# State space stage of a hybrid decoder: foreign chunks summed in PSUM, decay exponents from split bf16 parts

## The edit

The 15 chunks ahead get a pass of their own. The decay from each of their tokens to the end of chunk 14 is computed at once for all 15 (`wgtf`), each chunk's inputs are weighted with it, and four matmuls a chunk add into four PSUM banks from chunk 0 to 14; `H` is copied out at the end. Within the same pass the sums of the own chunks are made, and the cumulative sum `acs` and `log(dt) - acs` are turned to heads by tokens and split into three bf16 parts each (`acs3`, `lda3`). For an own chunk the exponent of 4 heads is then six bf16 matmuls into one bank: the causal mask as -1e30, the source part and the target part spread by `hsel`. As dt is within the exponent, `xdt` and the masked product `CBm` go, and the inputs are used unscaled. GpSimd's `Dm` goes. The scaling of `p_yo` by `eacs` moves from one VectorE operation to eight of ScalarE, `p_cb` is copied by ScalarE, `p_yd` has two banks, and the norm of the chunk before is taken in four steps.

```diff
+    hs = np.zeros((128, 32, 128), np.float32)
+    for h in range(32):
+        hs[[h, 64 + h, 96 + h], h, :] = 1.0
+    c["hsel"] = hs.reshape(128, 4096)
+    c["negm"] = np.tile(np.where(k[:, None] > k[None, :], np.float32(-1e30), np.float32(0.0)), (1, 4)).astype(np.float32)
...
+                eacs = sb(es, "eacs", [128, NOT, 32])
+                wgt = sb(es, "wgt", [128, NOT, 32])
+                cdec = sb(es, "cdec", [128, NOT, 32])
+                hsel = sb(es, "hsel", [128, 4096], BF16)
+                neg = sb(es, "neg", [128, 512], BF16)
+                acs3 = sb(es, "acs3", [128, NOT * 128], BF16)
+                lda3 = sb(es, "lda3", [128, NOT * 128], BF16)
...
+                    xsb = sbs(esa, 4, "xsbf", [128, 2560], BF16)
+                    xw = sbs(esa, 2, "xwf", [128, 2048], BF16)
...
+                    parts = [(OT0, 9), (OT0 + 9, 8)]
+                    turns = [(4 * i, min(4, NOT - 4 * i)) for i in range(5)]
+                    own_after = {1: 0, 3: 1}
+                    turn_after = {5: 0, 7: 1, 9: 2, 11: 3, 13: 4}
...
+                    @blk.gpsimd
+                    def _(pool):
+                        pool.dma_start(out=hsel, in_=hsel_d).then_inc(*k_ld.up())
+                        pool.dma_start(out=neg, in_=negm_d).then_inc(*k_ld.up())
+                        own = dtAall[:, OT0:32, :]
+                        pool.tensor_copy(pos4, BL(own, 2, [128, NOT, 4, 32])).then_inc(*rep_d.up())
+                        pool.tensor_scalar(neg4, BL(own, 2, [128, NOT, 4, 32]), -1.0, 0.0, ALU.mult, ALU.add).then_inc(*rep_d.up())
+                        pool.wait_ge(*lnd_d.at(1))
+                        pool.tensor_copy(lnd4, BL(lnd, 2, [128, NOT, 4, 32])).then_inc(*rep_d.up())
+                        pool.wait_ge(*k_ld.at(2))
...
+                        def load(c):
+                            if c >= 4:
+                                sp.wait_ge(*st_mm.at(c - 3))
+                            sp.dma_start(out=xsb[c % 4], in_=XSB[c * 128:(c + 1) * 128, :]).then_inc(*xs_ld[c % 4].up())
...
+                        def sums(c0, n):
+                            pe.matmul(p_a[:, 0:32 * n], tri, flat(dtAall[:, c0:c0 + n, :]))
+                            pe.matmul(p_b[:, 0:32 * n], ones, flat(dtAall[:, c0:c0 + n, :])).then_inc(*sum_mm.up())
+
+                        def turn(i):
+                            j0, n = turns[i]
+                            if i == 0:
+                                pe.wait_ge(*rep_d.at(3))
+                            else:
+                                pe.wait_ge(*hi_d.at(2 * i))
+                                pe.wait_ge(*r1_d.at(2 * i))
+                            for q in range(n):
+                                m = pe.matmul(p_x[0][:, q * 128:(q + 1) * 128], pos4[:, j0 + q].rearrange("p r h -> p (r h)"), tri)
+                            m.then_inc(*x_mm.up())
+                            for q in range(n):
+                                pe.matmul(p_x[1][:, q * 128:(q + 1) * 128], lnd4[:, j0 + q].rearrange("p r h -> p (r h)"), identf, start=True, stop=False)
+                                m = pe.matmul(p_x[1][:, q * 128:(q + 1) * 128], neg4[:, j0 + q].rearrange("p r h -> p (r h)"), tri, start=False, stop=True)
+                            m.then_inc(*x_mm.up())
+
+                        sums(0, OT0)
+                        for c in range(OT0):
+                            pe.wait_ge(*xw_d.at(c + 1))
+                            for g in range(4):
+                                m = pe.matmul(p_h[g], xsb[c % 4][:, 2048 + g * 128:2048 + (g + 1) * 128], xw[c % 2][:, g * 512:(g + 1) * 512],
+                                              start=(c == 0), stop=(c == OT0 - 1))
+                            m.then_inc(*st_mm.up())
+                            if c == 0:
+                                sums(*parts[0])
+                            if c == 2:
+                                pe.wait_ge(*acs_d.at(1))
+                                pe.wait_ge(*dnd_d.at(1))
+                                pe.wait_ge(*dnd_e.at(3))
+                                sums(*parts[1])
+                            if c + 1 in turn_after:
+                                turn(turn_after[c + 1])
...
+                        def own_part(i):
+                            c0, n = parts[i]
+                            j = slice(c0 - OT0, c0 - OT0 + n)
+                            act.wait_ge(*sum_mm.at(i + 2))
+                            act.copy(flat(acs[:, j]), p_a[:, 0:32 * n]).then_inc(*acs_d.up())
+                            act.activation(flat(cdec[:, j]), p_b[:, 0:32 * n], AF.Exp).then_inc(*dnd_e.up())
+                            act.wait_ge(*acs_d.at(i + 1))
+                            act.activation(flat(eacs[:, j]), flat(acs[:, j]), AF.Exp).then_inc(*dnd_e.up())
+                            act.wait_ge(*dnd_d.at(i + 1))
+                            act.activation(flat(dnd[:, j]), flat(dnd[:, j]), AF.Exp).then_inc(*dnd_e.up())
+
+                        def split(i):
+                            j0, n = turns[i]
+                            cols, w = slice(j0 * 128, (j0 + n) * 128), n * 128
+                            for x, dst in enumerate((acs3, lda3)):
+                                act.wait_ge(*x_mm.at(2 * i + x + 1))
+                                act.copy(dst[:, cols], p_x[x][:, 0:w]).then_inc(*hi_d.up())
+                            for x, dst in enumerate((acs3, lda3)):
+                                act.wait_ge(*r1_d.at(2 * i + x + 1))
+                                act.copy(dst[64:128, cols], rest[x][64:128, 0:w]).then_inc(*mid_d.up())
+                            for x, dst in enumerate((acs3, lda3)):
+                                act.wait_ge(*r2_d.at(2 * i + x + 1))
+                                act.copy(dst[96:128, cols], rest[x][96:128, 0:w]).then_inc(*lo_d.up())
+
+                        act.wait_ge(*sum_mm.at(1))
+                        act.copy(flat(tot), p_b[:, 0:32 * OT0]).then_inc(*tot_d.up())
+                        act.wait_ge(*dndf_d.at(1))
+                        act.activation(flat(wgtf), flat(wgtf), AF.Exp).then_inc(*dndf_e.up())
+                        act.wait_ge(*lnd_m.at(1))
+                        act.activation(flat(lnd), flat(lnd), AF.Ln).then_inc(*lnd_d.up())
+                        for c in range(OT0):
+                            if c in own_after:
+                                own_part(own_after[c])
+                            if c in turn_after:
+                                split(turn_after[c])
+                        act.wait_ge(*st_mm.at(OT0))
+                        for g in range(4):
+                            act.copy(H[:, g * 512:(g + 1) * 512], p_h[g]).then_inc(*h_out.up())
+                            act.copy(Hb[:, g * 512:(g + 1) * 512], p_h[g]).then_inc(*h_out.up())
...
+                        dve.wait_ge(*tot_d.at(1))
+                        for c in range(OT0 - 2, -1, -1):
+                            if c < OT0 - 2:
+                                dve.wait_ge(*chain.now())
+                            dve.tensor_tensor(tot[:, c, :], tot[:, c, :], tot[:, c + 1, :], ALU.add).then_inc(*chain.up())
+                        dve.wait_ge(*chain.now())
+                        dve.tensor_tensor(flat(wgtf), flat(tot), p_a[:, 0:32 * OT0], ALU.subtract).then_inc(*dndf_d.up())
+                        dve.tensor_scalar(lnd, dtall[:, OT0:32, :], 1e-37, 1.0, ALU.max, ALU.mult).then_inc(*lnd_m.up())
+                        dve.wait_ge(*dndf_e.at(1))
+                        dve.tensor_tensor(wgtf, wgtf, dtall[:, 0:OT0, :], ALU.mult).then_inc(*wgtf_d.up())
+                        dve.wait_ge(*wgtf_d.at(1))
+
+                        def own_part(i):
+                            c0, n = parts[i]
+                            j = slice(c0 - OT0, c0 - OT0 + n)
+                            dve.wait_ge(*dnd_e.at(3 * i + 1))
+                            dve.wait_ge(*acs_d.at(i + 1))
+                            dve.tensor_tensor(flat(dnd[:, j]), p_b[:, 0:32 * n], flat(acs[:, j]), ALU.subtract).then_inc(*dnd_d.up())
+
+                        def own_weight(i):
+                            c0, n = parts[i]
+                            j = slice(c0 - OT0, c0 - OT0 + n)
+                            dve.wait_ge(*dnd_e.at(3 * i + 3))
+                            dve.tensor_tensor(wgt[:, j], dnd[:, j], dtall[:, c0:c0 + n, :], ALU.mult).then_inc(*wgt_d.up())
+
+                        def rest_1(i):
+                            j0, n = turns[i]
+                            cols, w = slice(j0 * 128, (j0 + n) * 128), n * 128
+                            for x, dst in enumerate((acs3, lda3)):
+                                dve.wait_ge(*hi_d.at(2 * i + x + 1))
+                                if i >= 1:
+                                    dve.wait_ge(*lo_d.at(2 * (i - 1) + x + 1))
```

(140 more changed lines are left out.)

193 lines of the change are left out of this document (66 added, 127 removed).

## The program it belongs to

```python
a_cs = jnp.cumsum(dt * A, axis=2)                       # inside a chunk
xdt = x * dt[..., None]
seg = a_cs[:, :, :, None] - a_cs[:, :, None, :]
decay = jnp.exp(jnp.where(causal, seg, -jnp.inf))
cb = jnp.einsum('bclgn,bcsgn->bclsg', Cm, Bm)
y_diag = jnp.einsum('bclsgr,bcsgrp->bclgrp', cb[..., None] * decay, xdt)
decay_end = jnp.exp(a_cs[:, :, -1:] - a_cs)
states = jnp.einsum('bcsgn,bcsgrp->bcgrpn', Bm, xdt * decay_end[..., None])
chunk_decay = jnp.exp(a_cs[:, :, -1])
def step(hs, inp):
    st, dec = inp
    return dec[..., None, None] * hs + st, hs
_, prev = lax.scan(step, h0, (states, chunk_decay))     # over the chunks
y_off = jnp.einsum('bclgn,bcgrpn->bclgrp', Cm, prev) * jnp.exp(a_cs)[..., None]
# y = y_diag + y_off + d_skip * x;  then rms_norm(y * silu(z))
```

## Where the time went without the edit

| | |
|---|---|
| time, median of 3 runs | 4340.62 us (4293.73 to 4386.72) |
| the profiled execution | 4299.88 us, span of its slowest core 4298.3 us |
| VectorE (DVE) busy, whole span | 2069.9 us (48%) |
| TensorE (PE) busy, whole span | 3277.7 us (76%) |
| ScalarE (ACT) busy, whole span | 1388.4 us (32%) |
| GpSimd (POOL) busy, whole span | 910.1 us (21%) |
| 1600 to 1700 us: DVE, PE, ACT, POOL busy | 79.93, 49.07, 25.79, 33.05 us |
| 1600 to 1700 us: granted TensorE clock | 0.65 of full speed |
| GpSimd `Dm_u` (L1860), 136 of them | 199.7 us, mean 1474 ns |
| TensorE `p_seg_u` (L1689), 272 passes | 232.5 us, mean 965 ns |

### Its profile

One profiled execution on the slowest core, in us unless ns is written; L12 is line 12 of the kernel. 1 busy time (PEld: TensorE's weight loads), 2 busy tenths in 40 slices (PEclk: granted clock), 3 DMA queues, 4 the chain that ended last, 5 costly groups with the idle time before them and its releaser, 6 DMA issues.

```text
span 4298.3 us, 55244 instructions; the slowest of 8 cores (4262.2 to 4298.3 us)
## 1 busy us (share of the span) xinstructions
PE 3277.7 (76%) x19062; PEld 1663.5 (39%) x19062; DVE 2069.9 (48%) x2179; ACT 1388.4 (32%) x2050; POOL 910.1 (21%) x791
## 2 busy tenths in 40 slices
PE   3487999999624545454379997979999687569999
PEld 1343444444211222222156663434444355234444
DVE  3643544555567787777146662224432144411122
ACT  2523555555322222222146663311112112221111
POOL 2530000000002433333000001531115420641113
PEclk7698999999756666655655557989999898779999
DMA  7474343444212122121784425457633730246422
GB/s 199 139 236 104 94 104 108 103 105 113 105 61 73 52 53 64 47 70 29 163 208 139 143 93 152 137 94 145 125 95 108 150 112 31 98 81 75 46 69 103
DMA packets 431038, 453.97 MB, mean 106 GB/s; under 512 B 246472, under 2 KB 361040, under 8 KB 424112
## 3 DMA queue, kind: packets, MB, share of 16 engines
q1 hardware_dynamic: 280304, 351.23, 26.4%
q0 software_dynamic: 138160, 85.10, 14.4%
q10 hardware_dynamic: 12304, 14.12, 1.2%
HBM read 376.04 MB, written 142.59 MB: 121 GB/s over the span
## 4 chain that ended last, share of the span: by engine, by line
PE 58%; DVE 15%; issue 10%; DMA 8%; ACT 4%; POOL 2%; SPq 1%; ACTq 1%; DVEq 1%; POOLq 0%
PE pf2a_u L1428 7%; PE pgu_u L699 7%; PE pgu_u L545 7%; PE pgu_u L540 7%; PE pf2d_u L1446 6%; PE pf_u L2393 4%; DMA mw_u<-ada_w 3%; DVE Mt_u L1811 3%; PE pf2d_u L1441 2%; DVE H_u L1829 2%; PE pcv_u L899 2%; PE pfc_u L860 1%; PE p_o_u L2166 1%; DVE n0t_u L360 1%; DVE H_u L1834 1%
## 5 line engine op out<-in xcount | busy, mean ns | idle before, releaser
L1428 PE MATMUL pf2a_u<-hT_u,Wc_u 128*128 128x512 bf16 x1536 | 365.4, 381 | 18.5 <-DMA Wc_u<-hy_w_in 18.5
L540 PE MATMUL pgu_u<-hTn_u,Wgu_u 128*128 128x512 bf16 (+1 forms) x1584 | 343.7, 359 | 23.2 <-DMA Wgu_u<-ffn_w_up 23.2
L545 PE MATMUL pgu_u<-hTn_u,Wgu_u 128*128 128x512 bf16 (+1 forms) x1584 | 342.2, 358 | 7.9 <-DVE hid_u L594 7.9
L1555 DVE SCALAR_TENSOR_TENSOR acc_u<-raw_u,cw_u,acc_u 128x2048 f32<-128x2048 f32 x144 | 338.6, 2352 | 15.0
L1860 POOL TENSOR_TENSOR Dm_u<-tri_s_u,dtAall_u 128x512 f32<-128x512 f32 x136 | 199.7, 1474 | 621.7 <-PE p_seg_u L1689 615.1
L699 PE MATMUL pgu_u<-Wd_u,hid_u 128*128 128x512 bf16 (+1 forms) x1452 | 320.5, 383 | 0.9 <-DVE hid_u L594 0.9
L1446 PE MATMUL pf2d_u<-hT_u,Wq_u 128*128 128x512 bf16 (+1 forms) x1472 | 305.9, 354 | 3.5 <-DMA Wq_u<-hy_w_in 3.5
L1689 PE MATMUL p_seg_u<-Dm_u,ustr_s_u 128*128 128x512 f32 x272 | 232.5, 965 | 99.1 <-ACT Lt_u L1753 80.9
L2262 DVE TENSOR_TENSOR Pbl_u<-Ptl_u,Eh_u 128x1024 bf16<-128x1024 f32 (+1 forms) x208 | 232.1, 1139 | 113.7 <-ACT Ptl_u L2204 106.8
L594 DVE TENSOR_TENSOR hid_u<-sgl_u,pgu_u 128x512 bf16<-128x512 f32 (+1 forms) x198 | 123.4, 629 | 330.2 <-PE pgu_u L545 309.0
L563 ACT ACTIVATE sgl_u<-pgu_u 128x512 f32<-128x512 f32 (+1 forms) x198 | 109.4, 553 | 522.6 <-PE pgu_u L540 490.9
(11 more groups left out here) (272 smaller groups left out, 5631.0 us busy)
## 6 DMA issues: line engine op xcount, KB each, us to landing
xt_u<-xe SPq DMA_DIRECT2D x48, 512.0 KB, 4.0
X<-xt_u SPq DMA_DIRECT2D x48, 512.0 KB, 2.6
mw_u<-ada_w SPq DMA_DIRECT2D x48, 512.0 KB, 5.2
XSB<-stg_u SPq DMA_DIRECT2D x80, 256.0 KB, 3.4
xsb_u<-XSB SPq DMA_DIRECT2D x32, 640.0 KB, 6.9
ZS<-zst_u SPq DMA_DIRECT2D x17, 1024.0 KB, 6.3
ztl_u<-ZS SPq DMA_DIRECT2D x17, 1024.0 KB, 9.6
mw_u<-ada_w POOLq DMA_DIRECT2D x32, 512.0 KB, 5.6
```

Source lines behind the costliest of these rows:

```text
L540: m = pe.matmul(pgu[2 * (a % 3)][:, 0:n], Wgu[ft % RW][:, 0, k, :], hT[:, k, c0:c0 + n], start=(k == 0), stop=(k == 7))
L545: m = pe.matmul(pgu[2 * (a % 3) + 1][:, 0:n], Wgu[ft % RW][:, 1, k, :], hT[:, k, c0:c0 + n], start=(k == 0), stop=(k == 7))
L1428: m = pe.matmul(pf[r % 3], Wc[cbk % 2][:, k, ci * 128:(ci + 1) * 128], hT[:, k, tt * 512:(tt + 1) * 512], start=(k == 0), stop=(k == 7))
L1555: dve.scalar_tensor_tensor(acc[hv], rw[:, kk + o:kk + o + 2048], cw[:, ct * 4 + kk:ct * 4 + kk + 1], acc[hv], ALU.mult, ALU.add).then_inc( ...
```

## Timing with the edit

The kernel now needs 3.4% less time.

The changed kernel takes 4143.83 us (median of 9 runs) beside 4292.64 us of the kernel before (median of 10, timed in turn with it); the ratio is 0.9655, with a 95% interval of 0.9643 to 0.9667. That is 149 us less, or about 3.5% faster. Some runs of every kernel had one die at a lower clock and took longer, and the ratios, and the times of the experiments, leave them out.

The account below looks back on a forecast made before the run. The prediction took the state space stage to be paced by VectorE, with handovers around it. It summed 65 us for the chunks ahead and 220 us for the own ones to 285 us less, giving 4050 us, range 3970 to 4130.

Parts of the forecast that it names:

- 65 us for the 15 chunks ahead: Chunks ahead: VectorE keeps only xw, 2.3 of 10.2 us; about 100 us expected in place of 165, 65 us less.
- 220 us for the 17 own ones: Own chunks of the state space stage: 13 us less each, 17 x 13 = 220 us.
- I take 30 to 31 us for an own chunk, 13 less: Own chunks, taken as paced by VectorE: 30 to 31 us each in place of 43.4, 13 less.
- 12.2 were forecast: VectorE, own chunk: faster Mt 5.7 us, no xdt 3.1, no p_cb masking 0.7, no p_yo scaling 2.7; 12.2 us less.
- ScalarE has idle time for the scaling of `p_yo`: ScalarE, own chunk: 32 more small activations of 0.22 us, 7 us a chunk, for which it has idle time.
- GpSimd's `Dm` slowed VectorE: VectorE, own chunks: without Dm the mask product Mt returns from 1416 ns to about 0.7 us, 5.7 us a chunk.
- TensorE's new exponents cost it no more time than the old: TensorE: two fp32 passes of 965 ns become about three bf16 widths of 0.61 us at the low clock, no loss.
- The rival that made the kernel slower: ScalarE's activations and six matmuls a mask in series with VectorE: own chunk 50 us, kernel 4410; over 2% slower: chance 0.02.

## Review

### Why the prediction was wrong

It forecast 4050 us, in a range of 3970 to 4130, and the changed kernel took 4143.83. "Faster" was right, at a little over half of the size. It added two terms: 65 us for the 15 chunks ahead and 220 us for the 17 own ones. In the traces of core 0 the first part, up to the first own mask product, fell by 86 us (182.6 to 96.8) and the own part by 62 us (736.2 to 673.8).

The miss is larger than 4050 beside 4143.83 looks. The sum of 285 us was taken off the 4340.62 us measured for the kernel before ahead of the prediction; from the 4292.64 us measured beside the changed kernel the same sum gives 4008 us, 136 less than measured. That the forecast came within 94 us is in part luck of the starting value; and the term for the chunks ahead, too small, hid a little of the excess in the one for the own chunks.

**The main cause of the measured gain is the pass over the chunks ahead.** The kernel before with only this pass, its own chunks as they were, took 0.9732 of its time, 115 us less (105 to 125), beside 149 us for the whole change. For these chunks VectorE had scaled the state and added to it once each, 10.7 us a chunk; under whole decays only the weighting of the inputs is left, and the sum is made in PSUM (no run parts these two). The prediction had the mechanism right and the size too small: it gave the new pass 100 us and the old 165. In the trace the way from the projection's end to the first own mask product went from 182.6 us to 74.8 us with the pass alone, and to 96.8 us in the changed kernel, where the splitting of the decays shares it.

**The step that failed is "I take 30 to 31 us for an own chunk, 13 less".** It took VectorE's load off the chunk and left its waits as they were. VectorE's busy time fell by 9.7 us a chunk, 12.2 were forecast, and the gating product below took back 3.0 of it; but its idle time rose from 9.3 to 15.6 us, and the chunk went from 44.1 to 40.7 us only. The runs showed three places where this came from:

- The gating product (VectorE multiplies the output by `ztl`) ran into GpSimd's skip product (`d_skip * x`), as both are released by the same operation. It took 5.5 us on average in place of 2.5. With the skip product released one operation later, and nothing else, the kernel took 55 us less.
- ScalarE has idle time for the scaling of `p_yo`, the prediction said. ScalarE did have idle time, and the eight activations took the 0.22 us each that were forecast (120.2 us for 544). But that idle time was spent in waits at the head of its queue, for VectorE's gate and for the transposes, with the scalings and exponentials behind them. With the sum of squares one place later in the queue the kernel took 40 us less, with no work removed.
- The scaling itself takes 1.76 us between a product and the sum that needs it, and was one VectorE operation of 0.68 us. Put back on VectorE it made the kernel 28 us shorter, though VectorE did 46.6 us more. How much of this is the 1.76 us and how much the place behind other waits in ScalarE's queue, the run does not part.

With all three edits the kernel took 4030 us, 108 us less than the changed one, and an own chunk 34.3 us. So most of the gain that was missing, 108 of 136 us, sat in these three. The remaining distance to 30 us was not examined.

**What was right.** GpSimd's `Dm` slowed VectorE, and without it the mask product went from 1416 to 689 ns. That was worth a good deal on the path: the kernel before with `Dm` left out took 90 us less, with 38.5 us a chunk and 645 us for the own part in place of 736. In it VectorE's mask products and `xdt` took 110 us less, and its waits for exponentials 16.5 us more, which is near the 92 us that the own part lost; TensorE's waits for `Dm` itself, which went too, were 17.2 us in all before. The changed kernel's 674 us for the own part, with even less work on VectorE, show that the three losses above took back more than its other savings gave.

TensorE's new exponents cost it no more time than the old: two fp32 passes took 232.2 us for 136 masks before, the six bf16 matmuls 75.9 + 76.3 + 74.4 = 226.6 us after, at about the same granted clock over the own chunks (0.63 and 0.61 of full speed, between the levels of 1.2 and 2.4 GHz, that is, at the lower one for most of the time). In the kernel without `Dm` the fp32 passes took 204.9 us, at 0.65, so they are no gain over passes that need not wait. The rival that made the kernel slower named the series of ScalarE's activations with VectorE, which did come true in part, but it priced a chunk at 50 us. Its 4410 us does not follow from its own terms: 17 chunks of 6.6 us more and 65 us less for the chunks ahead give 4388 from 4340.62.

One row was read as that of another chunk. The scaling at 1314.19 us is the 15th, of chunk 14 (timeline before, the profiled core):

```profile
1300.65 2.29 DVE L1829 TENSOR_TENSOR H_u<-H_u,cdec_u 128x2048 f32<-128x2048 f32 x1
...
1346.45 2.28 DVE L1829 TENSOR_TENSOR H_u<-H_u,cdec_u 128x2048 f32<-128x2048 f32 x1
```

So a chunk ahead took 10.7 us in most steps and not 10.2 (the one at 1300.65 is the 14th, 13 steps and 140 us after 1160.7), and an own one 44.1 us, from 1346.45 to 2008.1 in 15 steps, and not 43.4. Neither changes the forecast much.

The move of the transposes' copies in ScalarE's queue was not tried. VectorE waits 5.25 us a chunk behind them in the changed kernel; with the scaling of `p_yo` back on VectorE the wait at that place is 2.21 us, for TensorE's product. Nor was it tried why GpSimd came first at the gate: it waits for its input and then for VectorE in the changed kernel, and started 0.03 us ahead of the gating product, and the other way round in the kernel before, where without `Dm` it started 0.03 us behind and left the gating product at 2.29 us in all chunks but one.

### What to carry to other kernels

When work is taken off the engine that paces a loop, add up the path again and not only that engine's load: the loop goes on to the next chain of handovers, and an engine's idle time is free only if its queue is not standing at a wait when the new work is ready. Move late, non-urgent steps (a norm's statistics, a copy out) behind the urgent ones in each in-order queue. And when a GpSimd operation loses its place in a longer queue, look at what it will start beside: a removal can leave two operations that start on the same semaphore.

### What the runs showed of the hardware

Of two products of 128x2048 with fp32 output, one on VectorE with both inputs in SBUF and one on GpSimd, which reads its bf16 input from SBUF, the one that started 0.03 us later was held for nearly all of the other. In the changed kernel GpSimd started at 1556.47 us and took 3.62 us, and VectorE, at 1556.50, took 5.74 in place of 2.29. In the kernel before without `Dm`, VectorE started at 1636.73 us and took its 2.29 us, and GpSimd, at 1636.76, took 5.74. So the same pair costs the path of VectorE 3.45 us or nothing, as the start falls. In the changed kernel it cost VectorE in 16 of the 17 chunks (the last gate has no product beside it and took 2.29 us). The Trainium skill states this in "SBUF — State Buffer", section "Who interferes with whom": the two share a port as an exclusive lock, a VectorE operation with two SBUF inputs contends with a GpSimd one that reads SBUF, and the order of issue decides who blocks. By that rule, these traces agree, in both orders.

The Trainium skill's "Perfetto Trace Analysis", section "Optimizing Scalar/DVE Operations", says that with a saturated VectorE it may make sense to hand operations to ScalarE. Here VectorE was busy 79% of an own chunk before and 62% with the whole change, ScalarE's part in it included; taking the scaling back from ScalarE made the changed kernel 28 us faster.
